# The second head's share of the softmax scaling goes from VectorE to GpSimd, in two attentions of a two-layer backbone block

## The chip, the cores and the metric

The kernel runs on one core of one Trainium2 chip. The metric is device time in microseconds (us), from the median of several runs. Traces come from one profiled execution; times in them count from the first instruction. TensorE is PE in the profile, VectorE is DVE, ScalarE is ACT, GpSimd is POOL and SyncE is SP.

## The reference, cut to what matters

The block works on 256 latent and 256 context tokens of width 1024, in two layers. In each layer the latent queries go through three kinds of attention; this is a cut of them, for one block of queries.

```python
s_loc = jnp.where(valid, einsum('..qd,..kd->..qk', qb, kb) * scale, NEG_INF)     # A: 8 heads, a mask and a sink
s_ctx = jnp.einsum('..qd,..kd->..qk', qb, kc) * scale
p = jax.nn.softmax(jnp.concatenate([s_loc, s_ctx, sk], axis=-1), axis=-1)
o = p[..., :nk] @ vb + p[..., nk:nk + L] @ vc

s = jnp.where(valid, s + bias, NEG_INF)                                          # B: 8 heads, a bias by position
p = jax.nn.softmax(jnp.concatenate([s, s_c], axis=-1), axis=-1)

p = jax.nn.softmax(s, axis=-1)                                                   # C: 4 heads of two maps each
a = (p[:, :, 0] - lam * p[:, :, 1])
```

Then the three results are projected, gated and merged, and a retrieval stage (PEER) picks 128 experts for each token and gathers their rows from memory.

## The kernel before

Each engine runs a program written out by hand; semaphores order them. The latent attention of layer `l` is `attention(l)` on TensorE (line 863), ScalarE (1518) and VectorE (2098). It has 24 steps: 12 units `u`, each for two tiles `qt` of 128 queries. A unit is a pair of heads in A (`u` 0 to 3, steps 0 to 7, "masked"), a pair of heads in B (`u` 4 to 7, steps 8 to 15, "biased"), and one head with its two maps in C (`u` 8 to 11, steps 16 to 23). `a` counts steps over the whole kernel, and buffers alternate by `a % 2`. A step has 512 keys for each of the pair's two rows of probabilities.

What a step does, in the names used below:

- **scores**, PE L877: the pair's scores into two PSUM banks. They wait until the exponentials of two steps earlier have read these banks (`exp_ready`).
- **maxima**, DVE L2117 to L2122: adds the mask or the bias to the scores (L2117), takes the maximum (L2118), in masked steps takes the sink in (L2120, L2121), and negates (L2122, `max_ready`).
- **exponentials**, ACT L1533 (in masked steps L1531 first), with their sums.
- **normalise**, DVE L2131 (the sink's share, masked steps only), L2132 (reciprocals of both sums), L2135 (scales the first head's 512 probabilities, `p0`) and L2136 (the second head's, `p1`), then `prob_ready`.
- **transposes**, PE L889: eight, four for each head. **probt copy**, ACT L1545. **values**, PE L911, a step later. **copy_y**, DVE L2146, two steps later.

TensorE's order in loop pass `n` is scores(n+2), transposes(n), values(n-1). VectorE's order in pass `i` is maxima(i+1), normalise(i), copy_y(i-2).

The bias of a biased step is a table of 128 x 512 words (256 KB), brought in by a DMA that GpSimd issues in `biases(l)` (L1867). There are two buffers for it: tile `b` of the layer's eight goes to buffer `b % 2`. The first two are issued before the attention; tile `b` from the third on waits for `max_ready` of the step that used tile `b - 2`, which has then been added:

```python
if b % 8 >= 2:
    back = [k for k, v in BIASED.items() if v == b - 2][0]
    pool.wait_ge(max_ready, back + 1)
u = b % 8
pool.dma_start(bias_l[l][:, b % 2, :, :], bias_in[l, u // 2, u % 2, :, :, :])\
```

Between `biases(0)` and `biases(1)` GpSimd issues the experts' gathers. Each attention stands between other stages on all the engines: TensorE's program calls it whole, after the projections and before the merge, and SyncE's ring of four weight loads (1 MB each) is filled while it runs.

Of the kernel before, what the change touches and what calls it, by code (L numbers as in the profile page):

```python
# [76 lines left out]
STEP0 = [0, CTX0 + len(CTX_STEPS)]  # L77
BIASED = {}
# [149 lines left out]
def build(nc, x_in, small_in, lambda_in, const_in_dram, rope_in, bias_in, stream_in, experts_in, out):  # L228
# [3 lines left out]
    ALU = mybir.AluOpType  # L232
# [4 lines left out]
    with ctx:  # L237
        def sb(name, shape, dt=fp32):
            return ctx.enter_context(nc.sbuf_tensor(name, shape, dt))

        def sem(name):
            return ctx.enter_context(nc.semaphore(name))
# [7 lines left out]
        stat = sb("stat", [P, 2, 12])  # L250
# [50 lines left out]
        def words(at, count):  # L301
            return big[:, at:at + count]
# [33 lines left out]
        def squarely(at):  # L336
            return words(at, 2048).rearrange("p (b m k) -> p b m k", b=2, m=2)

        prob_l = squarely(15872), squarely(8704)
        probt_l = squarely(17920), squarely(10752)  # L340
        bias_l = [words(at, 1024).rearrange("p (b m k) -> p b m k", b=2, m=2) for at in (22528, 20480)]
# [57 lines left out]
        bias_arrived = [sem(f"bias_arrived{i}") for i in range(2)]  # L399
# [3 lines left out]
        mod_row_copied = sem("mod_row_copied")  # L403
        mod_cols_done = sem("mod_cols_done")
        mod_cols_copied = sem("mod_cols_copied")
        mod_ready = sem("mod_ready")
        lam_dots = sem("lam_dots")
        lam_exps = sem("lam_exps")
# [14 lines left out]
        max_ready = sem("max_ready")  # L423
        exp_ready = sem("exp_ready")
        prob_ready = sem("prob_ready")
# [180 lines left out]
        def _(pe):  # L606
# [256 lines left out]
            def attention(l):  # L863
                steps = STEPS[l]

                def scores(n):
                    _, s, u, qt = steps[n]
                    a = STEP0[l] + n
                    q = UNIT_AT[("abc"[u // 4] + "q", u % 4)]
                    k = UNIT_AT[("abc"[u // 4] + "k", 0 if u < 4 else u % 4)]  # L870
                    if n >= 2:
                        pe.wait_ge(exp_ready, a - 1)
                    for m in range(2):
                        rows64 = slice(64 * m, 64 * m + 64)
                        query = feature(l, s, q)[rows64, qt * P:(qt + 1) * P]
                        for at, ks in enumerate([0, 1] if s == 0 else [1]):
                            last = mm(ps[:, 2 * (a % 2) + m, at * N_LAT:(at + 1) * N_LAT], query,  # L877
                                      feature(l, ks, k)[rows64, :], start=True, stop=True)
                    last.then_inc(scores_done, 1)

                def transposes(n):
                    _, s, u, qt = steps[n]
                    a = STEP0[l] + n
                    pe.wait_ge(prob_ready, a + 1)
                    if a >= 1:
                        pe.wait_ge(probt_copied, a)
                    for m in range(2 if u < 8 else 1):
                        for t in range(TT if s == 0 else 2):
                            last = nc.tensor.transpose(ps[:, 4 + m, t * P:(t + 1) * P],  # L889
                                                       prob_l[l][:, a % 2, m, t * P:(t + 1) * P], ident)  # L890
                    last.then_inc(probt_done, 1)

                def values(n):
                    _, s, u, qt = steps[n]
                    a = STEP0[l] + n
                    nt = TT if s == 0 else 2
                    pe.wait_ge(probt_copied, a + 1)
                    if a >= 2:
                        pe.wait_ge(y_copied, a - 1)
                    y = ps[:, 6 + a % 2, 0:P]  # L900
                    for m in range(2 if u < 8 else 1):
                        for t in range(nt):
                            tile = TT - nt + t
                            if u < 4:
                                v, at = value_tile(l, 0, tile)[:, 64 * m:64 * m + 64], slice(64 * m, 64 * m + 64)
                            elif u < 8:
                                c0 = 128 * (u - 4) + 64 * m
                                v, at = value_tile(l, 1, tile)[:, c0:c0 + 64], slice(64 * m, 64 * m + 64)
                            else:
                                v, at = value_tile(l, 2, tile)[:, 128 * (u - 8):128 * (u - 7)], slice(0, 128)  # L910
                            last = mm(y[at, :], v, probt_l[l][:, a % 2, m, t * P:(t + 1) * P],  # L911
                                      start=(t == 0), stop=(t == nt - 1))
                    last.then_inc(y_done, 1)

                pe.wait_ge(proj_copied, PROJ0[4] if l else PROJ0[1])
                pe.wait_ge(roped, (l + 1) * len(ROPED))
                pe.wait_ge(v_copied, V0[4] if l else V0[1])
                scores(0)
                scores(1)
                for n in range(len(steps)):  # L920
                    if n + 2 < len(steps):
                        scores(n + 2)
                    transposes(n)
                    if n >= 1:
                        values(n - 1)
                values(len(steps) - 1)
# [929 lines left out]

        @block.gpsimd
        def _(pool):
            def biases(l):
                for a, b in BIASED.items():  # L1860
                    if (a >= STEP0[1]) != (l == 1):
                        continue
                    if b % 8 >= 2:
                        back = [k for k, v in BIASED.items() if v == b - 2][0]
                        pool.wait_ge(max_ready, back + 1)
                    u = b % 8
                    pool.dma_start(bias_l[l][:, b % 2, :, :], bias_in[l, u // 2, u % 2, :, :, :])\  # L1867
                        .then_inc(bias_arrived[b % 2], 16)

            def gather(r):  # L1870
                for n in range(PICKS):
                    m = r * PICKS + n
                    if n % QUARTER == 0:
                        pool.wait_ge(index_ready, QUARTERS * r + n // QUARTER + 1)
                    if m >= SLOTS:
                        pool.wait_ge(row_used, (m - SLOTS) // 2 + 1)
                    nc.gpsimd.indirect_dma_start(  # L1877
                        out=rows[:, m % SLOTS, :], out_offset=None, in_=experts_in,
                        in_offset=bass.IndirectOffsetOnAxis(ap=index[:, r % 2, n:n + 1], axis=0))\
                        .then_inc(rows_in[m % SLOTS], 16)  # L1880
                    if r == 1 and n == 80:
                        pool.wait_ge(keys_done, 16)
                        pool.dma_start(rope_l[1], rope_in).then_inc(rope_in_sem, 16)

            pool.wait_ge(mod_row_copied, MOD_FIRST)
            pool.dma_start(rope_l[0], rope_in).then_inc(rope_in_sem, 16)
            biases(0)
            gather(0)
            gather(1)
            pool.wait_ge(x_ready, 48)  # L1890
            biases(1)
            gather(2)


        @block.vector
        def _(dve):
            v = nc.vector
            order = [0]

            def link(ins):  # L1900

                order[0] += 1
                ins.then_inc(dve_order, 1)
                dve.wait_ge(dve_order, order[0])
# [193 lines left out]
            def attention(l):  # L2098
                steps = STEPS[l]
                prob, bias, yt = prob_l[l], bias_l[l], yt_l[l]  # L2100
# [23 lines left out]
                def normalise(i):  # L2124
                    _, s, u, qt = steps[i]
                    a = STEP0[l] + i
                    nk = T if s == 0 else N_CTX
                    st = stat[:, a % 2, :]
                    dve.wait_ge(exp_ready, a + 1)
                    if u < 4:  # L2130
                        link(v.tensor_tensor(st[:, 4:6], st[:, 4:6], st[:, 6:8], ALU.add))  # L2131
                    link(v.reciprocal(st[:, 8:10], st[:, 4:6]))  # L2132
                    p0, p1 = prob[:, a % 2, 0, 0:nk], prob[:, a % 2, 1, 0:nk]
                    if u < 8:
                        v.tensor_scalar(p0, p0, st[:, 8:9], None, ALU.mult)  # L2135
                        v.tensor_scalar(p1, p1, st[:, 9:10], None, ALU.mult).then_inc(prob_ready, 1)  # L2136
                    else:
                        link(v.tensor_scalar(p1, p1, st[:, 9:10], lam[:, 8 + l:9 + l], ALU.mult, ALU.mult))
                        v.scalar_tensor_tensor(p0, p0, st[:, 8:9], p1, ALU.mult, ALU.add).then_inc(prob_ready, 1)
# [557 lines left out]
```

## Time and profile before

| | |
|---|---|
| median of 3 runs | 3066.49 us (3065.45 to 3068.71) |
| the profiled execution | 3064.86 us, its span 3063.0 us |
| TensorE busy | 2321.0 us (76%) |
| VectorE busy | 1862.3 us (61%) |
| ScalarE busy | 1232.7 us (40%) |
| GpSimd busy | 861.9 us (28%) |
| first latent attention | about 239 to 326 us |
| second latent attention | about 2118 to 2204 us |

The span is the time from the first to the last instruction, and the 1.9 us between it and the execution's own time lie around it. Busy shares are averages over stages with different limits, so for a change that touches two stages of some 86 us each, those stages have to be read on their own.

### The profile page before, as it was taken

To read this page: it belongs to the slowest core of one execution; us is meant where nothing else is said; L and a number is where in the kernel's file an instruction comes from. 1 tells how busy PE (TensorE), PEld (TensorE's weight loads), DVE (VectorE), ACT (ScalarE), POOL (GpSimd) and SP (SyncE) were. 2 spreads that over 40 slices of the span, in tenths; PEclk is the share of its full clock that TensorE was granted. 3 is DMA by queue.
4 is the path that set the end of the run, shared out by engine and by line. 5 is a ranking of instruction groups with operands and counts; after the bars stand their busy time and mean duration, and the time that the engine had idled before them with its cause. 6 is when DMAs were issued, how large, how long until landed. Compare 5 with 4: busy or idle time off the path is not lost.

```text
span 3063.0 us, 33317 instructions
## 1 busy us (share of the span) xinstructions
PE 2321.0 (76%) x11404; PEld 1344.8 (44%) x11404; DVE 1862.3 (61%) x4473; ACT 1232.7 (40%) x3357; POOL 861.9 (28%) x790
## 2 busy tenths in 40 slices
PE   6998998777779997856555778768998865555555
PEld 4787896444336653412111344237898521111111
DVE  3228645776565555479776554446854786666654
ACT  4216533345643324343444333244643343333333
POOL 0000002333233333334444434310000344444442
PEclk8999998989989998977777999879999977778777
DMA  6631346989999999999999999952153999999996
GB/s 270 233 124 35 111 163 247 413 348 421 421 421 417 420 421 405 421 365 381 420 421 421 403 421 421 421 216 105 34 181 126 390 387 421 421 421 422 422 422 271
DMA packets 139705, 1011.33 MB, mean 330 GB/s; under 512 B 15632, under 2 KB 15760, under 8 KB 17168
## 3 DMA queue, kind: packets, MB, share of 16 engines
q0 software_dynamic: 112032, 810.08, 64.2%
q1 hardware_dynamic: 27216, 196.45, 16.6%
q10 hardware_dynamic: 288, 2.69, 0.2%
q8 instruction: 90, 1.47, 0.2%
q14 instruction: 79, 0.65, 0.1%
HBM read 1008.10 MB, written 1.05 MB: 329 GB/s over the span
## 4 chain that ended last, share of the span: by engine, by line
PE 43%; DMA 31%; DVE 15%; ACT 6%; POOL 3%; issue 3%; ACTq 0%; POOLq 0%; SPq 0%; DVEq 0%
DMA att<-experts_in,att 29%; PE ps L1265 13%; DVE att L2457 5%; PE ps L611 4%; PE ps L613 4%; PE ps L612 4%; PE ps L1126 4%; POOL att L1877 3%; PE ps L1175 2%; PE ps L911 2%; DVE ring_lo L1924 2%; DMA ring<-stream_in 2%; ACT wt_hi L1372 1%; ACT att L1670 1%; PE ps L877 1%
## 5 line engine op out<-in xcount | busy, mean ns | idle before, releaser
L1265 PE MATMUL ps<-att 128*64 128x512 f32 x3072 | 976.2, 769 | 637.3 <-ACT att L1670 637.2
L1877 POOL DMA_INDIRECT att<-experts_in,att x768 | 851.5, 1109 | 1735.0 <-PE ps L1265 1145.5
L2457 DVE CUSTOM_DVE_ANT_0 att<-att 128x1024 f32<-128x1024 f32 x768 | 932.7, 1225 | 643.7 <-DMA att<-experts_in,att 639.8
L1265 PEld LDWEIGHTS ps<-att 128*64 128x64 f32 x3072 | 222.7, 161 | 1273.8 <-ACT att L1670 926.4
L1663 ACT ACTIVATE att<-att 128x1 f32<-128x1 f32 x768 | 154.6, 201 | 1006.0 <-DVE att L2457 1004.8
L1924 DVE TENSOR_TENSOR ring_lo<-ring,wt_hi 128x2048 fp32r<-128x2048 f32 x68 | 155.8, 2292 | 240.3 <-ACT wt_hi L1372 240.2
L1670 ACT ACTIVATE att<-const,att 128x64 f32<-128x64 f32 x768 | 267.1, 348 | 72.3 <-ACT att L1665 2.2
L1665 ACT ACTIVATE att<-att 128x1 f32<-128x1 f32 x768 | 226.1, 294 | 25.0
L1372 ACT ACTIVATE wt_hi<-ring 128x2048 fp32r<-128x2048 f32 x68 | 129.8, 1910 | 160.9 <-PE ps L613 86.5
L611 PE MATMUL ps<-h,wt_hi 128*128 128x256 f32 (+1 forms) x360 | 113.6, 316 | 14.1 <-DVE ring_lo L1924 7.6
L1867 POOL DMA_DIRECT2D att<-bias_in x16 | 8.9, 556 | 393.7 <-DVE stat L2122 373.6
L612 PE MATMUL ps<-h,wt_hi 128*128 128x256 f32 (+1 forms) x360 | 111.5, 310 | 0.0
L613 PE MATMUL ps<-h,ring_lo 128*128 128x256 f32 (+1 forms) x360 | 111.4, 309 | 0.0
L1126 PE MATMUL ps<-spare,ring 128*128 128x256 f32 x384 | 89.0, 385 | 0.0
L1188 PE MATMUL ps<-spare,ring 128*128 128x256 f32 x384 | 87.5, 383 | 0.0
L1126 PEld LDWEIGHTS ps<-spare,ring 128*128 128x128 f32 x384 | 72.5, 192 | 20.8 <-issue 8.1
L611 PEld LDWEIGHTS ps<-h,wt_hi 128*128 128x128 f32 x360 | 70.7, 196 | 24.1 <-DVE ring_lo L1924 13.2
L1188 PEld LDWEIGHTS ps<-spare,ring 128*128 128x128 f32 x384 | 71.5, 190 | 22.0 <-issue 13.0
L768 PE MATMUL ps<-att,ring 128*128 128x256 f32 x336 | 79.2, 389 | 0.0
L768 PEld LDWEIGHTS ps<-att,ring 128*128 128x128 f32 x336 | 62.9, 192 | 28.8 <-issue 20.9
L613 PEld LDWEIGHTS ps<-h,ring_lo 128*128 128x128 f32 x360 | 70.8, 197 | 2.9
L612 PEld LDWEIGHTS ps<-h,wt_hi 128*128 128x128 f32 x360 | 70.9, 197 | 2.7
(255 smaller groups left out, 3673.4 us busy)
## 6 DMA issues: line engine op xcount, KB each, us to landing
ring<-stream_in SPq DMA_DIRECT2D x183, 1024.0 KB, 8.2
att<-experts_in,att POOLq DMA_INDIRECT x768, 12.8
att<-bias_in POOLq DMA_DIRECT2D x16, 256.0 KB, 2.9
spare<-stream_in SPq DMA_DIRECT2D x3, 1024.0 KB, 7.1
x<-x_in ACTq DMA_DIRECT2D x1, 2048.0 KB, 8.6
out<-att SPq DMA_DIRECT2D x1, 1024.0 KB, 3.9
const<-const_in ACTq DMA_DIRECT2D x1, 576.0 KB, 10.7
att<-lambda_in SPq DMA_DIRECT2D x1, 256.0 KB, 9.7
```

The lines of the kernel that those rows point to most:

```text
L611: mm(dst, a[0], b[0], start=start, stop=False)
L612: mm(dst, a[0], b[1], start=False, stop=False)
L613: return mm(dst, a[1], b[0], start=False, stop=stop)
L1126: last = mm(ps[:, 2 + item % 6, 0:N_CTX], raw_slot(p0, b), src, start=(c == 0), stop=(c == count - 1))
L1188: last = mm(ps[:, pq_bank(r, u), 0:N_LAT], raw_slot(p0, u * DC + c), h2_plain[:, c, :], start=(c == 0), stop=(c == DC - 1))
L1265: last = mm(ps[HALF * s:HALF * (s + 1), d, :], diag[:, (m + s) % DIAGS, :], rows[:, (m + s) % SLOTS, D + 512 * d:D + 512 * (d + 1)], start ...
L1372: nc.scalar.activation(wt_hi[:, d % 2, :], ring[:, DENSE[d] % RING, :], ACT.Copy)\
L1665: nc.scalar.activation(acts[:, n:n + 1], acts[:, n:n + 1], ACT.Copy, scale=gates[:, r % 2, n:n + 1])\
L1670: nc.scalar.activation(diag[:, m % DIAGS, :], fold, ACT.Copy, scale=acts[:, n:n + 1])\
L1877: nc.gpsimd.indirect_dma_start(out=rows[:, m % SLOTS, :], out_offset=None, in_=experts_in, in_offset=bass.IndirectOffsetOnAxis(ap=index[:, ...
L1924: v.tensor_tensor(ring_lo[:, DENSE[d] % RING, :], ring[:, DENSE[d] % RING, :], wt_hi[:, d % 2, :], ALU.subtract)\
L2457: v.tensor_tensor_reduce(out=u_row, in0=u_row, in1=dup[:, n // HK, n % 2, :], scale=1.0, scalar=0.0, op0=ALU.mult, op1=ALU.add, accum_out= ...
```

## The change

In the masked and biased steps of both latent attentions (steps 0 to 15) VectorE scales only the first head's probabilities, and signals `prob_ready` after them. GpSimd waits for this signal and scales the second head's, in place, with the reciprocal that VectorE wrote, and signals a new semaphore, `second_scaled`. TensorE does its four transposes of the first head on `prob_ready` as before, and waits for `second_scaled` ahead of the other four. VectorE waits for `second_scaled` of two steps earlier before it overwrites the reciprocals. The context's attention and the C steps are as they were.

`biases(l)` on GpSimd has become `attention(l)`, in which the bias loads stand between the scalings: tile `b + 2` is issued after the scaling of the step that used tile `b`.

```diff
@@ tensor, attention(l).transposes
                     for m in range(2 if u < 8 else 1):
+                        if m:
+                            pe.wait_ge(second_scaled, 16 * l + n + 1)
                         for t in range(TT if s == 0 else 2):
@@ gpsimd
-            def biases(l):
-                for a, b in BIASED.items():
-                    if (a >= STEP0[1]) != (l == 1):
-                        continue
-                    if b % 8 >= 2:
-                        back = [k for k, v in BIASED.items() if v == b - 2][0]
-                        pool.wait_ge(max_ready, back + 1)
-                    u = b % 8
-                    pool.dma_start(bias_l[l][:, b % 2, :, :], bias_in[l, u // 2, u % 2, :, :, :])\
-                        .then_inc(bias_arrived[b % 2], 16)
+            def bias(b):
+                l, u = b // 8, b % 8
+                pool.dma_start(bias_l[l][:, b % 2, :, :], bias_in[l, u // 2, u % 2, :, :, :])\
+                    .then_inc(bias_arrived[b % 2], 16)
+
+            def attention(l):
+                bias(8 * l)
+                bias(8 * l + 1)
+                for n in range(16):
+                    a = STEP0[l] + n
+                    pool.wait_ge(prob_ready, a + 1)
+                    p1, sums = prob_l[l][:, a % 2, 1, :], stat[:, a % 2, 9:10]
+                    nc.gpsimd.tensor_scalar(p1, p1, sums, None, ALU.mult).then_inc(second_scaled, 1)
+                    if a in BIASED and BIASED[a] % 8 < 6:
+                        pool.wait_ge(max_ready, a + 1)
+                        bias(BIASED[a] + 2)
@@ vector, attention(l).normalise
+                    if i >= 2 and u < 8:
+                        dve.wait_ge(second_scaled, 16 * l + i - 1)
                     link(v.reciprocal(st[:, 8:10], st[:, 4:6]))
                     p0, p1 = prob[:, a % 2, 0, 0:nk], prob[:, a % 2, 1, 0:nk]
                     if u < 8:
-                        v.tensor_scalar(p0, p0, st[:, 8:9], None, ALU.mult)
-                        v.tensor_scalar(p1, p1, st[:, 9:10], None, ALU.mult).then_inc(prob_ready, 1)
+                        v.tensor_scalar(p0, p0, st[:, 8:9], None, ALU.mult).then_inc(prob_ready, 1)
```

Two places show how the instructions now stand. The first is GpSimd's program for the first latent attention. Before, from the rope table's load to the first gather of expert rows (`experts_in`):

```order
L1886 DMA att<-rope_in 128x512 [waits mod_row_copied]
L1867 DMA att<-bias_in 128x512 x2
L1867 DMA att<-bias_in 128x512 [waits max_ready] x6
L1877 DMA att<-experts_in,att 128x2048 [waits index_ready]
L1877 DMA att<-experts_in,att 128x2048 x7
```

With the change, from the same rope load to the third of the six later bias loads:

```order
L1895 DMA att<-rope_in 128x512 [waits mod_row_copied]
L1864 DMA att<-bias_in 128x512 x2
L1874 ISA
L1874 TENSOR_SCALAR att<-att,stat 128x512 [waits prob_ready] x9
L1864 DMA att<-bias_in 128x512 [waits max_ready]
L1874 TENSOR_SCALAR att<-att,stat 128x512 [waits prob_ready]
L1864 DMA att<-bias_in 128x512 [waits max_ready]
L1874 TENSOR_SCALAR att<-att,stat 128x512 [waits prob_ready]
L1864 DMA att<-bias_in 128x512 [waits max_ready]
```

Each later bias load now stands behind a scaling that waits for `prob_ready` of the step whose tile it replaces.

The second place is VectorE's program in the biased steps of the first attention, from one bias addition to the next but one. Before:

```order
L2117 TENSOR_TENSOR ps<-ps,att 128x2x256 [waits bias_arrived1,scores_done]
L2118 TENSOR_REDUCE stat<-ps 128x2 [waits dve_order]
L2122 TENSOR_SCALAR stat<-stat 128x2 [waits dve_order]
L2132 RECIPROCAL stat<-stat 128x2 [waits exp_ready]
L2135 TENSOR_SCALAR att<-att,stat 128x512 [waits dve_order]
L2136 TENSOR_SCALAR att<-att,stat 128x512
L2146 COPY att<-ps 128x128 [waits y_done]
L2117 TENSOR_TENSOR ps<-ps,att 128x2x256 [waits bias_arrived0,scores_done]
```

With the change:

```order
L2126 TENSOR_TENSOR ps<-ps,att 128x2x256 [waits bias_arrived1,scores_done]
L2127 TENSOR_REDUCE stat<-ps 128x2 [waits dve_order]
L2131 TENSOR_SCALAR stat<-stat 128x2 [waits dve_order]
L2143 RECIPROCAL stat<-stat 128x2 [waits second_scaled,exp_ready]
L2146 TENSOR_SCALAR att<-att,stat 128x512 [waits dve_order]
L2156 COPY att<-ps 128x128 [waits y_done]
L2126 TENSOR_TENSOR ps<-ps,att 128x2x256 [waits bias_arrived0,scores_done]
```

The second scaling is gone from between the first and the copy, the reciprocal has one wait more, and the bias addition of the next step but one follows the first scaling with only a copy between them.

## Rows read from the trace of the kernel before

**Rows 1.** Page, part 1: busy time of each engine, share of span, instructions.
```profile
PE 2321.0 (76%) x11404; PEld 1344.8 (44%) x11404; DVE 1862.3 (61%) x4473; ACT 1232.7 (40%) x3357; POOL 861.9 (28%) x790
```

**Rows 2.** Chain that ended last, by time, 250 to 292 us: start, us, what.
```profile
255.94 0.41 DVE att L2136
256.35 0.04 issue
256.39 1.09 PE ps L889 x8
...
275.85 1.51 PE ps L911 x16
277.36 1.07 PE ps L877 x8
278.43 1.02 PE ps L889 x8
```

**Rows 3.** Timeline, masked steps: start, us, instruction [idle before <-releaser].
```profile
256.45 0.69 DVE L2117 TENSOR_TENSOR ps<-ps,const 128x512 f32<-128x512 f32 x1
...
259.18 0.49 DVE L2135 TENSOR_SCALAR att<-att,stat 128x512 f32<-128x512 f32 x1
259.58 0.48 DVE L2136 TENSOR_SCALAR att<-att,stat 128x512 f32<-128x512 f32 x1
...
260.11 0.86 PEld L889 LDWEIGHTS ps<-const,att 128*128 128x128 f32 x8 [0.45 <-DVE att L2136]
...
260.17 0.69 DVE L2117 TENSOR_TENSOR ps<-ps,const 128x512 f32<-128x512 f32 x1
```

**Rows 4.** Timeline, biased steps of the first attention; the two bias additions are one step apart.
```profile
273.26 0.17 DVE L2122 TENSOR_SCALAR stat<-stat 128x2 f32<-128x2 f32 x1
...
273.68 1.14 PE L877 MATMUL ps<-att 64*128 64x256 f32 x8
273.73 0.54 POOL L1867 DMA_DIRECT2D att<-bias_in  x1 [3.07 <-DVE stat L2122]
273.94 0.55 DVE L2136 TENSOR_SCALAR att<-att,stat 128x512 f32<-128x512 f32 x1
...
274.88 0.70 DVE L2117 TENSOR_TENSOR ps<-ps,att 128x512 f32<-128x512 f32 x1 [0.19 <-PE ps L877]
...
277.14 0.48 DVE L2135 TENSOR_SCALAR att<-att,stat 128x512 f32<-128x512 f32 x1
...
278.49 0.70 DVE L2117 TENSOR_TENSOR ps<-ps,att 128x512 f32<-128x512 f32 x1 [0.20 <-PE ps L877]
```

**Rows 5.** Bias loads in the first attention, 200 to 310 us: durations; issue to landing.
```profile
L1867 POOL DMA_DIRECT2D att<-bias_in x6: 536/536/613, 270.0 to 288.2; - x6
...
DMA to landing us min/median/max: 2.8/2.9/3.0
```

**Rows 6.** The second scaling, and the nearest other operations of 128 x 512 or on GpSimd.
```profile
L2136 DVE TENSOR_SCALAR att<-att,stat x32: 478/481/554, 244.6 to 2176.0; 128x512 f32<-128x512 f32 x32
L1533 ACT ACTIVATE att<-ps,stat x96: 668/678/689, 241.7 to 2198.5; 128x512 f32<-128x512 f32 x96
L1877 POOL DMA_INDIRECT att<-experts_in,att x768 | 851.5, 1109 | 1735.0 <-PE ps L1265 1145.5
35.53 1.11 POOL L1867 DMA_DIRECT2D att<-bias_in  x2
```

**Rows 7.** Stretches, core 0: us, busy of PE, PEld, DVE, ACT, POOL, PEclk, DMA share, GB/s.
```profile
243.00:247.00 4.00, 3.81 (x16) 2.77 (x16) 3.57 (x10) 1.67 (x7) 0.00 (x0) 0.50 0.00 0
255.00:270.00 15.00, 14.76 (x130) 11.62 (x128) 14.31 (x42) 10.46 (x25) 0.00 (x0) 1.00 0.01 3
2830.00:2840.00 10.00, 5.41 (x18) 1.23 (x20) 7.69 (x21) 3.38 (x12) 4.67 (x4) 0.83 1.01 422
```

**Rows 8.** Timeline of TensorE: its pause at the first attention's head, and a late one.
```profile
243.19 2.09 PE L877 MATMUL ps<-att 64*128 64x256 f32 x8 [6.52 <-ACT att L1533]
...
2824.91 3.23 PE L1265 MATMUL ps<-att 128*64 128x512 f32 x8 [3.03 <-ACT att L1670]
```

More of the change, by code:

```diff
@@ L405, in build @@
         mod_cols_copied = sem("mod_cols_copied")
+        second_scaled = sem("second_scaled")
         mod_ready = sem("mod_ready")
@@ L1886, in _ @@
             pool.dma_start(rope_l[0], rope_in).then_inc(rope_in_sem, 16)
-            biases(0)
+            attention(0)
             gather(0)
@@ L1890, in _ @@
             pool.wait_ge(x_ready, 48)
-            biases(1)
+            attention(1)
             gather(2)
```

## The prediction

> **What bounds the kernel now.** I read the page's busy shares first [rows 1]. TensorE leads with 76% and GpSimd is idle for most of the span, but that is an average over all stages. The change touches 32 steps in two latent attentions of some 86 us each, so the next view was the chain of work that ended last, inside the first of them. The reader should see there that in the masked steps the chain is transposes, values, scores on TensorE, round and round, with a gap of 0.04 us for issue once a step and, at the start of the piece, VectorE's second scaling in front of it; in the biased steps it is TensorE alone, with no gap [rows 2]. So TensorE and VectorE are both nearly full here, and the third view, the timeline, has to say by how much.
>
> In the masked steps one mask addition follows the other after 260.17 - 256.45 = 3.72 us, VectorE has no idle time, and TensorE's weight loads for the transposes wait 0.45 us for L2136 [rows 3]. That is VectorE's own pace: its work sets 3.72. In the biased steps, which lack three small VectorE instructions, the distance is 278.49 - 274.88 = 3.61 us, and VectorE waits about 0.2 us for the scores [rows 4]. This is TensorE's pace: 1.02 transposes + 1.51 values + 1.07 scores, which is 3.60 by the chain [rows 2]. So VectorE has 0.11 us a step to give in the masked steps before TensorE stops it, and nothing to give in the biased ones.
>
> **What is removed.** L2136 takes 0.48 us, 32 times, 15 us of busy time [rows 6]; started one behind the other the scalings are 0.40 us apart [rows 3], which is what VectorE's queue really gives back, 12.8 us in all. By TensorE's floor only the masked steps can turn it into time: at most 0.11 us for each of 16 steps, 1.8 us for the kernel. Any gain ends there.
>
> **What is added: GpSimd's scaling, price G.** The trace has no arithmetic of this size on GpSimd. Below, the same operation on VectorE took 0.48 us; above, the nearest whole GpSimd instruction, issuing a gather, took 1.11; ScalarE's 128x512 activation, between them, took 0.68 [rows 6]. I take 0.80, midway between the ends and somewhat above the slowest 128x512 row, as this engine's other rows are the longest of the group; the ends stay for the range. The Trainium skill's GPSIMD Engine Reference, section 3 (Performance versus the Vector engine), gives 769 ns for a one-input loop over 512 elements and calls GpSimd the wrong engine for elementwise work; by that figure the sum below would be 0.4 us lower. To G comes GpSimd's reaction to a signal of VectorE: max_ready's instruction ends at 273.26 + 0.17 = 273.43 and the load starts at 273.73, 0.30 us later [rows 4].
>
> **Masked steps.** The scaling isn't beside VectorE's own, as `prob_ready` now comes behind `p0`: it is beside TensorE's first four transposes (0.51 of 1.02 us). The second four must wait for it. Follow one round over two steps: `prob_ready`(n); reaction and G and 0.05 to TensorE = 1.15; second transposes 0.51; values(n-1) 1.51; scores(n+3) until VectorE can add the mask 1.20 (273.68 to 274.88 [rows 4]); from mask addition to L2135 2.73 (256.45 to 259.18) and 0.49 for L2135 [rows 3] = `prob_ready`(n+2). Together 7.59 for two steps, 3.80 a step against 3.72: +0.08, for 7 steps a layer, +1.1 us in all. With G at 0.48 the round is 7.27, or 3.63, close to the floor of 3.61: -1.5 for 14 steps if it gets there. With G at 1.11 it is 3.95: +3.2. So this term is small with either sign.
>
> **Biased steps: the load is late.** This is the term that decides. Before, tile b+2 was issued once step a's bias was added and its maximum taken (`max_ready`), some 1.15 us before the next bias addition (273.73 to 274.88), and was wanted only at the one after that, 278.49; with 2.9 us to land [rows 5] it came at 276.6, 1.9 us early, and nothing waits. Now GpSimd first waits for `prob_ready`(a). In VectorE's order this comes after maxima(a+1), and the very next thing but a copy is maxima(a+2), which wants tile b+2. The load can't have been issued when it is wanted. From the bias addition of step a+1 to that of step a+2:
>
> - to L2135: 277.14 - 274.88 = 2.26, and 0.48 for it [rows 4]
> - GpSimd's reaction 0.30 [rows 4], G 0.80
> - from the scaling's end to the load's start: between 0 (two loads stand back to back at 1.11 us [rows 6]) and another 0.30; I take 0.10, nearer to the back-to-back row, as `max_ready` is long there
> - issue to landing 2.90 [rows 5]
> - VectorE's reaction 0.05, like TensorE's to VectorE (the issue of 0.04 from 256.35 to 256.39 [rows 2])
>
> The sum is 6.89 us a step, against 3.61: +3.28. The round closes on itself: the addition that waited is followed by the next `prob_ready`, and that by the next load. It holds for tiles 3 to 8 of each layer, that is six steps, twice: 12 x 3.28 = +39.4 us. The Trainium skill's DMA: Bandwidth & Descriptors, under Anatomy of one DMA (SWDGE), has a load from GpSimd take a fixed 2.0 us, mostly the wait until the last byte is confirmed, and bytes at 436 GB/s; that would be an estimate of 2.6 us for 256 KB and a sum 3.6 us lower, but the row measures 2.9 and goes into the sum. What is queued behind the waiting addition is all of maxima and normalise, and through `prob_ready` TensorE's transposes and values, so nothing is made up elsewhere; SyncE's ring is full by then and the DMA engines are idle (a share of 0.01 [rows 7]), so a longer attention delays all that follows by its own length.
>
> **What costs nothing.** VectorE's new wait ahead of the reciprocal is for a scaling two steps old, issued a whole period before. The additional instruction of GpSimd (ISA) stands ahead of the first scaling, between 36.6 us, where the first loads are issued, and the first scaling near 245 us [rows 6]; even some tens of us lie under that idle stretch. After the last biased step the order is the old one. TensorE's clock: it has 3.61 us of work in 6.89, 52%. In a later stretch with 5.41 of 10 us busy the granted clock is 0.83, in the attention at full pace 1.00, and behind the pause of 6.52 us at its head 0.50, so 1.2 instead of 2.4 GHz [rows 7, 8]. The late loads hide a slower TensorE: even at 1.2 GHz throughout it would need 7.2 us a step, 0.3 more than the load allows. I put nothing in the sum, and up to 4 us (12 x 0.3) in the range.
>
> **Sum.** 39.4 + 1.1 = +40.5 us on the profiled execution's 3064.9, 3105.4. The median shown stands 1.6 higher: 3107.
>
> **The rivals.**
> *GpSimd is much slower than any row suggests*, say G = 2.0: the biased steps take 8.09 (+4.48 each, 53.8) and the masked ones (7.59 + 1.20) / 2 = 4.40 (+0.68 each, 9.5), +63, 3130. For it: a GpSimd instruction that only issues a gather takes 1.11; against it: both 128x512 rows are under 0.7. Chance 0.12.
> *The bias isn't late*, and masked steps fall to TensorE's pace: not slower. Its price is the 1.8 us above, 3065. It decides at the point where a load lands within 3.61 - (2.26 + 0.48 + 0.30 + 0.80 + 0.10 + 0.05) = -0.38 us of its issue, so even an instant transfer would be late by my reading. It needs a fault in that reading: `prob_ready` far ahead of where the order has it. 0.03.
> *The stalls slow TensorE's clock so that it, not the load, sets the biased steps*, and the low clock is carried into the C steps: +4 for the 12 steps, and two recoveries like that at the attention's head, where the first stretch at 0.50 did half of its work in 4 us, 2 us each: 3107 + 8 = 3115. For it, the 0.50 after a pause; against it, the 0.83 with pauses of 3.03 us, about as long as those to come (6.89 - 3.61 = 3.28) [rows 7, 8]. 0.10.
> My forecast has 0.75.
>
> **Range and chances.** Low: G 0.48, no gap, landing 2.8 [rows 5] gives 6.37 a step, 12 x 2.76 = 33.1, less 1.5: 3098. High: G 1.11, gap 0.30, landing 3.0 gives 7.50, 12 x 3.89 = 46.7, plus 3.2: 3116. With a share of the clock rival and of a slow G: 3096 to 3122. A measurement of this kernel tells about 0.2% (6 us) from no change. Slower by more than that is the forecast, both slow rivals and nearly any mixture: 0.96; within: 0.03; faster: 0.01, as no term reaches 6 us.
>
> **What would show it.** Right: VectorE's bias addition waits some 3 us, twelve times, and is released by a DMA; bias additions lie 6.9 us apart in the middle of the biased steps; GpSimd's scaling takes about 0.8; mask additions lie 3.8 apart; C steps and other stages as before. Wrong: bias additions at 3.6 apart, a scaling over 1.2 us, or a time that comes from outside the two attentions.

## The result, and the profile after

The changed kernel takes 3120.49 us in the median of 4 runs (3116.95 to 3123.49), the kernel before 3065.97 beside it (3062.10 to 3068.71). The ratio is 1.0178, with a 95% interval of 1.0161 to 1.0196: slower by some 54 us. The prediction said 3107, in a range of 3096 to 3122. The profiled execution took 3116.95 us with a span of 3115.1, 52.1 more than before.

The page's busy shares, beside [rows 1], show how little they say about such a loss. This is their row after the change:

```profile
PE 2332.4 (75%) x11404; PEld 1350.8 (43%) x11404; DVE 1850.0 (59%) x4441; ACT 1232.5 (40%) x3357; POOL 920.3 (30%) x822
```

VectorE lost 32 instructions and 12.3 us of busy time, GpSimd gained 32 and 58.4, and no engine became the bound of the whole. The loss is waiting. The two new waits, in the views of the line that loads the bias and of the line that scales on GpSimd (count, shortest, median and longest ns; the indented rows are who waited for it, in us, and how often):

```profile
L1864 POOL DMA_DIRECT2D att<-bias_in x16: 556/581/607, 35.6 to 2220.8; - x16
...
  DVE ps L2126: 55.0, 12
...
DMA to landing us min/median/max: 2.9/3.0/9.9
```

```profile
L1874 POOL TENSOR_SCALAR att<-att,stat x32: 1553/1565/1569, 243.9 to 2228.8; 128x512 f32<-128x512 f32 x32
...
  PEld ps L892: 23.2, 23
  PE ps L892: 16.9, 20
```

VectorE's bias addition (L2126 now) waits for the DMA exactly 12 times, 55.0 us in all, where it waited for none before. TensorE waits for the scaling ahead of its second transposes. And the scaling takes 1.565 us, 1.565/0.481 = 3.3 times what it took on VectorE [rows 6].

The chain that ended last shows one round of the biased steps, from one bias addition to the next (start, us, what); it answers to the lower half of [rows 2], which was TensorE alone:

```profile
280.13 0.71 DVE ps L2126
280.87 1.23 DVE stat L2127
...
282.40 0.50 DVE att L2146
282.90 0.10 issue
283.00 1.51 POOL att L1874
284.51 2.97 DMA att<-bias_in
...
287.57 0.71 DVE ps L2126
...
290.34 0.10 issue
290.44 1.51 POOL att L1874
291.95 4.11 DMA att<-bias_in
```

The timeline has the wait that ends this second load:

```profile
296.15 0.70 DVE L2126 TENSOR_TENSOR ps<-ps,att 128x512 f32<-128x512 f32 x1 [5.62 <-DMA att<-bias_in]
```

TensorE is gone from this stretch of the chain. A round is 287.57 - 280.13 = 7.44 us: 2.27 to L2146, 0.50 for it, 0.10 of GpSimd's reaction, 1.51 from the scaling's start to the load's, 2.97 of load and 0.09 up to the addition. Where a load took 4.11 the round took 8.58. Before, it was 3.61 [rows 4].

The timeline of the masked steps, beside [rows 3]:

```profile
255.42 0.49 DVE L2146 TENSOR_SCALAR att<-att,stat 128x512 f32<-128x512 f32 x1
...
256.00 1.56 POOL L1874 TENSOR_SCALAR att<-att,stat 128x512 f32<-128x512 f32 x1 [3.04 <-DVE att L2146]
...
256.19 0.66 PE L892 MATMUL ps<-const,att 128*128 128x128 f32 x4
...
256.32 0.70 DVE L2126 TENSOR_TENSOR ps<-ps,const 128x512 f32<-128x512 f32 x1 [0.21 <-PE ps L878]
...
257.62 0.66 PE L892 MATMUL ps<-const,att 128*128 128x128 f32 x4 [0.77 <-POOL att L1874]
...
260.92 0.70 DVE L2126 TENSOR_TENSOR ps<-ps,const 128x512 f32<-128x512 f32 x1 [0.80 <-PE ps L878]
```

The second four transposes start 0.06 us after the scaling ends, and what stands behind them on TensorE (values, scores) brings the next mask addition 4.60 us after this one; the one before came after 3.62. In the mean of two that is 4.11 against 3.72.

Adding up by the starts of VectorE's additions and of the last copy_y, first plus second attention, in us:

| | before | after | difference |
|---|---|---|---|
| steps 0 to 9, first addition to tenth | 32.14 + 32.14 | 34.49 + 34.45 | +4.7 |
| the six late loads, tenth addition to sixteenth | 21.64 + 21.63 | 45.65 + 46.01 | +48.4 |
| from there to the last copy_y | 32.98 + 32.98 | 33.52 + 36.12 | +3.7 |
| both attentions | 173.5 | 230.2 | +56.7 |
| all the rest of the span | 2889.5 | 2884.9 | -4.6 |

The last row isn't put down to the change: in the nine kernels profiled here it lies between 2880.9 (experiment 1, whose profiled run took 3067.69 us against its median of 3080.80) and 2893.8 (experiment 6), in no order that follows the edits. That is why attentions are compared below by their own length, and kernels by their ratios.

### The profile page after: what moved, and what is told of

Read it like the earlier page. It is cut to its first block, busy times and chain, and to the rows that moved or that the text cites. A ratio compares the mean times of both kernels' runs of the same rounds, so it can differ in the third digit from the quotient of the medians.

```text
span 3115.1 us, 33347 instructions
## 1 busy us (share of the span) xinstructions
PE 2332.4 (75%) x11404; PEld 1350.8 (43%) x11404; DVE 1850.0 (59%) x4441; ACT 1232.5 (40%) x3357; POOL 920.3 (30%) x822
## 4 chain that ended last, share of the span: by engine, by line
PE 39%; DMA 32%; DVE 16%; ACT 6%; POOL 4%; issue 3%; ACTq 0%; POOLq 0%; SPq 0%; DVEq 0%
DMA att<-experts_in,att 30%; PE ps L1268 12%; DVE att L2467 6%; PE ps L612 4%; PE ps L614 4%; PE ps L613 4%; PE ps L1129 4%; POOL att L1886 3%; PE ps L1178 2%; DMA ring<-stream_in 2%; DVE ring_lo L1933 1%; ACT wt_hi L1375 1%; DVE stat L2127 1%; DMA att<-bias_in 1%; ACT att L1673 1%
## 5 line engine op out<-in xcount | busy, mean ns | idle before, releaser
L1874 POOL TENSOR_SCALAR att<-att,stat 128x512 f32<-128x512 f32 x32 | 50.0, 1562 | 397.2 <-DVE att L2146 397.2
L892 PE MATMUL ps<-const,att 128*128 128x128 f32 x320 | 56.4, 309 | 44.9 <-DVE att L2146 21.9
L1536 ACT ACTIVATE att<-ps,stat 128x512 f32<-128x512 f32 x96 | 64.9, 682 | 43.9 <-DVE stat L2131 43.9
L612 PEld LDWEIGHTS ps<-h,wt_hi 128*128 128x128 f32 x360 | 70.6, 196 | 23.4 <-DVE ring_lo L1933 12.6
```

Of the source, the lines that this page charges most:

```text
L612: mm(dst, a[0], b[0], start=start, stop=False)
```

## The experiments

**1. The load ahead of its own step's scaling.** If the position of the load is the cost, moving it should give most of it back.

```diff
                 for n in range(16):
                     a = STEP0[l] + n
+                    if a in BIASED and BIASED[a] % 8 < 6:
+                        pool.wait_ge(max_ready, a + 1)
+                        bias(BIASED[a] + 2)
                     pool.wait_ge(prob_ready, a + 1)
                     p1, sums = prob_l[l][:, a % 2, 1, :], stat[:, a % 2, 9:10]
                     nc.gpsimd.tensor_scalar(p1, p1, sums, None, ALU.mult).then_inc(second_scaled, 1)
-                    if a in BIASED and BIASED[a] % 8 < 6:
-                        pool.wait_ge(max_ready, a + 1)
-                        bias(BIASED[a] + 2)
```

> The changed kernel, but on GpSimd each bias load stands ahead of its step's scaling and waits for max_ready alone, as before the change; GpSimd still scales all second heads. Theory (the load issued behind prob_ready and the scaling is late): the DMA waits ahead of the bias additions vanish, bias additions come to about (0.25 + 1.56 + 0.06 + 0.51 + 1.51 + 1.20 + 2.26 + 0.49) / 2 = 3.9 us apart in the mean of two, set by TensorE's wait for the second scaling; an attention takes about 91.7 us against 86.8 before and 113.7 to 116.6 changed, and the kernel about 3076 us. Rival (GpSimd's slow scaling itself is the cost, wherever the load stands): bias additions stay at 7.6 us apart and the kernel near 3120.

Measured: 3080.80 us in the median, ratio 1.0054 (1.0035 to 1.0073); the attentions take 92.3 and 92.7 us against 86.8 before and 113.7 and 116.6 changed. The waits for the DMA fell from 12 to 3 and from 55.0 us to 4.3, so the rival is out. (Line numbers shift by a few with each edit: in this kernel the scaling on GpSimd is L1877.) Three waits were left because in time the load doesn't stand where the program seems to put it. Its timeline on GpSimd:

```profile
274.09 1.55 POOL L1877 TENSOR_SCALAR att<-att,stat 128x512 f32<-128x512 f32 x1 [1.32 <-DVE att L2146]
275.60 0.58 POOL L1864 DMA_DIRECT2D att<-bias_in  x1
278.44 1.55 POOL L1877 TENSOR_SCALAR att<-att,stat 128x512 f32<-128x512 f32 x1 [2.26 <-DVE att L2146]
```

The load starts as the scaling of the step *before* ends, 275.60: VectorE does maxima(a) ahead of normalise(a-1), so `max_ready`(a) comes before the scaling of a-1 is even released, and the load sits through it. Landing about 3.0 us after its start it is some half a microsecond early; the three that are late took 3.7 to 4.2 us.

**2. The late load alone.** GpSimd does no scaling at all here.

```diff
                         pool.wait_ge(max_ready, back + 1)
+                        pool.wait_ge(prob_ready, back + 1)
```

> The kernel before, VectorE scales both heads, and only one thing is changed: the bias load on GpSimd waits for prob_ready of its step besides max_ready. Theory (late load): each bias addition waits for the DMA, 2.26 + 0.40 + 0.48 + 0.20 + 3.06 = 6.4 us apart, +2.8 us for 12 steps, +33 us, kernel near 3099. Rival (GpSimd's scaling is what costs): no change, 3066.

Measured: 3103.82 us, ratio 1.0127 (1.0102 to 1.0152); attentions 105.6 and 105.2 us, +37.2 in all; the masked steps are unchanged at 32.12 us. The bias additions of its timeline lie 6.76 us apart in the mean of twelve, not 6.4:

```profile
282.57 0.48 DVE L2137 TENSOR_SCALAR att<-att,stat 128x512 f32<-128x512 f32 x1
...
283.61 0.54 POOL L1868 DMA_DIRECT2D att<-bias_in  x1 [6.11 <-DVE att L2137]
...
286.64 0.70 DVE L2118 TENSOR_TENSOR ps<-ps,att 128x512 f32<-128x512 f32 x1 [3.38 <-DMA att<-bias_in]
```

The miss is in GpSimd's reaction: from the end of L2137 (VectorE's second scaling in this kernel) at 283.05 to the load 0.56 us, where I had put 0.20. The rival, by which nothing would change, is out: one wait on the wrong signal costs 37 us with all arithmetic where it was.

**3. GpSimd in the masked steps only.** This isolates the wait of the second transposes.

```diff
@@ tensor
-                        if m:
-                            pe.wait_ge(second_scaled, 16 * l + n + 1)
+                        if m and u < 4:
+                            pe.wait_ge(second_scaled, 8 * l + n + 1)
@@ vector
-                        v.tensor_scalar(p0, p0, st[:, 8:9], None, ALU.mult).then_inc(prob_ready, 1)
+                        last = v.tensor_scalar(p0, p0, st[:, 8:9], None, ALU.mult)
+                        if u >= 4:
+                            last = v.tensor_scalar(p1, p1, st[:, 9:10], None, ALU.mult)
+                        last.then_inc(prob_ready, 1)
@@ gpsimd (and VectorE's wait for second_scaled, now for 2 <= i < 10)
-                    pool.wait_ge(prob_ready, a + 1)
-                    p1, sums = prob_l[l][:, a % 2, 1, :], stat[:, a % 2, 9:10]
-                    nc.gpsimd.tensor_scalar(p1, p1, sums, None, ALU.mult).then_inc(second_scaled, 1)
+                    if n < 8:
+                        pool.wait_ge(prob_ready, a + 1)
+                        p1, sums = prob_l[l][:, a % 2, 1, :], stat[:, a % 2, 9:10]
+                        nc.gpsimd.tensor_scalar(p1, p1, sums, None, ALU.mult).then_inc(second_scaled, 1)
```

> GpSimd scales the second head in the masked steps only; in the biased steps VectorE scales both and the loads are issued as before the change. Theory (the second transposes wait for a scaling of 1.56 us): mask additions alternate and take 4.1 us in the mean of two against 3.72, +2.3 us for each attention, nothing changes in the biased steps, kernel +4.7 us, near 3071. Rival (VectorE is relieved and TensorE's wait is hidden): 3.6 us apart, 3064.

Measured: 3072.41 us, ratio 1.0022 (1.0009 to 1.0034). Steps 0 to 9 take 34.46 and 34.45 us, +2.3 in each attention as expected. Against what I had written, the stretch from the tenth addition to the sixteenth grew by 0.7 and 1.3 us, and this comes of its first step, which took 4.35 and 5.08 us. That step stands behind the scaling of step 7 in two ways. In the first attention its addition waited 0.80 us for TensorE's scores, which stood behind step 7's second transposes; the load was in time. In the second it waited 1.53 us for the load, which had started only as step 7's scaling ended (2155.99) and took 4.0 us.

**4. No second scaling.** The most that a free GpSimd could give.

```diff
-                        v.tensor_scalar(p0, p0, st[:, 8:9], None, ALU.mult)
-                        v.tensor_scalar(p1, p1, st[:, 9:10], None, ALU.mult).then_inc(prob_ready, 1)
+                        v.tensor_scalar(p0, p0, st[:, 8:9], None, ALU.mult).then_inc(prob_ready, 1)
```

> The kernel before without the second head's scaling in masked and biased steps (that part of the computation is left out), so what a free GpSimd would give at best. Theory (TensorE is full at 3.6 us a step): mask additions 3.61 us apart instead of 3.72, biased steps unchanged at 3.61, 1.5 to 1.8 us less in all, kernel near 3064.5. Rival (VectorE sets the pace throughout): 0.4 us less in all 32 steps, 12.8 us less, 3053.

Measured: 3062.05 us, ratio 0.9985 (0.9973 to 0.9998); the attentions take 85.83 us each, 1.85 us less in all. From the tenth addition to the sixteenth it is 21.64 us in both, what it was to a hundredth. Two mask additions of its timeline:

```profile
254.00 0.70 DVE L2117 TENSOR_TENSOR ps<-ps,const 128x512 f32<-128x512 f32 x1 [0.20 <-PE ps L877]
...
257.61 0.70 DVE L2117 TENSOR_TENSOR ps<-ps,const 128x512 f32<-128x512 f32 x1 [0.20 <-PE ps L877]
```

They are 3.61 apart, and VectorE now waits 0.20 us for the scores in masked steps too, as it did in the biased ones [rows 4]; TensorE is busy for 15.00 of the 15 us from 253 to 268. That is TensorE's floor. The rival, 12.8 us less, lies outside the interval, whose ends are 0.6 and 8.3 us less, and the attentions rule it out by themselves. What the medians differ by beyond the 1.85 us lies outside the attentions.

**5. Half of the columns on GpSimd.**

```diff
-                    p1, sums = prob_l[l][:, a % 2, 1, :], stat[:, a % 2, 9:10]
+                    p1, sums = prob_l[l][:, a % 2, 1, 0:256], stat[:, a % 2, 9:10]
```

> The changed kernel, but GpSimd scales only the first 256 of the second head's 512 probabilities (the other 256 stay unscaled, a part of the computation left out). Theory (GpSimd's time goes by the element, some 2.8 ns each over about 0.15 us fixed): the scaling takes 0.85 us, bias additions lie 7.44 - 0.71 = 6.7 us apart, mask additions (8.22 - 0.71) / 2 = 3.75 in the mean, attention about 106 to 108 us, kernel near 3108. Rival (about 1 us of it is fixed): 1.3 us, 7.2 us apart, near 3115.

Measured, in a single run: 3105.48 us; attentions 107.3 and 107.9. The scaling takes 0.922 us (with 7, below, 0.602 for 128 columns):

```profile
L1874 POOL TENSOR_SCALAR att<-att,stat x32: 913/922/927, 239.7 to 2218.7; 128x256 f32<-128x256 f32 x32
```

From 256 to 512 columns the time grows by 0.643 us, 2.51 ns each, and from 128 to 256 by 0.320, 2.50 ns each; 0.28 us is fixed. The price is by the element. It isn't VectorE's work beside it that makes it: in the changed kernel VectorE works beside the scaling in the masked steps and is idle for most of it in the late rounds, and all 32 scalings take between 1.553 and 1.569 us. Bias additions at 6.7 to 7.2 us apart (8.0 where a load was slow, twice) and mask additions at 3.79 in the mean follow it.

**6. Each load ahead of the scaling of the step before.** After 1, this is the position that the order on VectorE asks for.

```diff
-                for n in range(16):
+                for n in range(17):
                     a = STEP0[l] + n
-                    pool.wait_ge(prob_ready, a + 1)
-                    p1, sums = prob_l[l][:, a % 2, 1, :], stat[:, a % 2, 9:10]
-                    nc.gpsimd.tensor_scalar(p1, p1, sums, None, ALU.mult).then_inc(second_scaled, 1)
                     if a in BIASED and BIASED[a] % 8 < 6:
                         pool.wait_ge(max_ready, a + 1)
                         bias(BIASED[a] + 2)
+                    if n >= 1:
+                        pool.wait_ge(prob_ready, a)
+                        p1, sums = prob_l[l][:, (a - 1) % 2, 1, :], stat[:, (a - 1) % 2, 9:10]
+                        nc.gpsimd.tensor_scalar(p1, p1, sums, None, ALU.mult).then_inc(second_scaled, 1)
```

> GpSimd scales all second heads as in the change, but each bias load now stands ahead of the scaling of the step before, so that it is issued on max_ready with nothing in front of it, as before the change. Theory (load and scaling add up, each on its own): what is left is the wait of the second transposes, bias additions 3.85 to 3.95 us apart in the mean, no wait on a DMA over 1 us, attention 91.5 to 92.5 us, kernel 3077. Rival (GpSimd's load and scaling are in each other's way wherever they stand): waits on the DMA stay, attention 95 us or more, kernel 3085.

Measured: 3079.70 us in the median of 12, against 3068.82 of before, ratio 1.0033 (1.0022 to 1.0044); attentions 92.0 and 92.6 us. The bias additions lie 4.0 us apart in the mean, 0.1 above what I had written, and no wait on a bias load is left. The load starts and GpSimd goes on to the scaling (L1878 here; VectorE's scaling of the first head is L2147, its `max_ready` L2132):

```profile
276.20 0.62 POOL L1864 DMA_DIRECT2D att<-bias_in  x1 [2.20 <-DVE stat L2132]
276.85 1.58 POOL L1878 TENSOR_SCALAR att<-att,stat 128x512 f32<-128x512 f32 x1
279.81 0.58 POOL L1864 DMA_DIRECT2D att<-bias_in  x1 [1.39 <-DVE stat L2132]
280.44 1.57 POOL L1878 TENSOR_SCALAR att<-att,stat 128x512 f32<-128x512 f32 x1
```

The second pair shows where the 0.1 comes from. VectorE's scaling ended at 280.12 (279.63 + 0.49), and GpSimd's started not 0.10 but 0.32 us later, as the load's own 0.58 us of issuing lay in between.

So the two costs come apart. GpSimd's scaling with timely loads costs +11.1 us in the attentions (184.6 against 173.5), and the late loads on top of it +45.7 (230.2 against 184.6). How the loss is shared out depends on the order: the late loads alone cost +37.2 (experiment 2), and the two alone add up to 48.3 of the 56.7. The rest comes of their standing one behind the other, as each late round also holds the scaling, 7.64 us against 6.76 in the mean. Against experiment 1 the better place of the load brought little, 184.6 us against 185.0 in the attentions, and their ratios, 1.0033 and 1.0054, don't differ beyond their intervals.

**7. A version meant to beat the one before.** In the masked steps alone GpSimd takes the last quarter of the second head's row, and TensorE waits for it ahead of its eighth transpose.

```diff
@@ against experiment 3, tensor
-                        if m and u < 4:
-                            pe.wait_ge(second_scaled, 8 * l + n + 1)
                         for t in range(TT if s == 0 else 2):
+                            if m and t == 3 and u < 4:
+                                pe.wait_ge(second_scaled, 8 * l + n + 1)
@@ gpsimd
-                        p1, sums = prob_l[l][:, a % 2, 1, :], stat[:, a % 2, 9:10]
+                        p1, sums = prob_l[l][:, a % 2, 1, 384:512], stat[:, a % 2, 9:10]
@@ vector
-                        if u >= 4:
-                            last = v.tensor_scalar(p1, p1, st[:, 9:10], None, ALU.mult)
+                        if u < 4:
+                            p1 = prob[:, a % 2, 1, 0:384]
+                        last = v.tensor_scalar(p1, p1, st[:, 9:10], None, ALU.mult)
```

> A version made to beat the one before: in the masked steps GpSimd scales only the last 128 of the second head's 512 probabilities, VectorE the first 384, and TensorE waits for GpSimd ahead of the last transpose only; biased steps as before the change. Theory (TensorE's floor of 3.61 us, GpSimd under 0.6 us for 128 columns and hidden behind seven transposes): mask additions 3.61 to 3.65 us apart against 3.72, at best 1 us less in each attention, 85.9 to 86.4 us, kernel within 0.1% of before. Rival (a fixed part of GpSimd's time comes back as a wait): mask additions over 3.72 us apart, attention above 86.8.

Measured: 3066.39 us in the median of 12 against 3068.82, ratio 0.9991 (0.9982 to 1.0000), which is no difference that this measurement can tell. By its trace, mask additions lie 3.66 us apart, a little above what I had written, and steps 0 to 9 take 31.94 and 31.83 us instead of 32.14. Nothing waits for GpSimd's scaling. But the second attention lost more than it had gained to one load: a bias addition stood at [1.24 <-DMA att<-bias_in], and the attention took 87.30 us. That load took 4.3 us, and it started late too:

```profile
2150.72 0.60 POOL L1875 TENSOR_SCALAR att<-att,stat 128x128 f32<-128x128 f32 x1 [2.81 <-DVE att L2150]
2151.27 0.60 POOL L1864 DMA_DIRECT2D att<-bias_in  x1
```

Its `max_ready` had come at 2149.52, so with the 0.30 us of [rows 4] it could have started at 2149.82; it sat through step 7's scaling. Started then, and as slow, it would by estimate have landed at 2154.1, before the addition was due (2155.67 - 1.24 = 2154.43). So the rule of this case bit once more, in the version meant to avoid it; the quarter row with experiment 6's place for the loads was not run.

## Why the prediction was right, and where its sizes were off

**What bounds the kernel.** Right. That TensorE's floor is 3.61 us, so that VectorE's relief can give at most 1.8 us, was the claim most easily doubted; experiment 4 gave 1.85 us.

**The late load.** Right in place, count and sign: 12 waits, released by the DMA, with each round closing on the next; experiments 2 and 6 show it from both sides, by adding it alone and by taking it alone away. Its size was low, 6.89 us a round against (45.65 + 46.01) / 12 = 7.64. By terms, in the mean of the twelve: L2146 and the way to it 2.79 (mine 2.74); reaction 0.11 (0.30); scaling up to the load's start 1.51 (0.80 + 0.10); from there to the addition 3.23 (2.95), of which ten lie at 3.05 in the mean and two at 4.08 and 4.20. The measured terms add up to 7.64. Twelve times the difference of 0.75 is 9.0 us, +48.4 against +39.4.

**The price of GpSimd's scaling** is the term that was mis-sized: 1.565 us, above the upper end of 1.11 that I drew from its nearest row. An instruction that issues a gather says nothing of arithmetic over 512 columns; I had no row, and the bound from the others on 128x512 was a hope. The Trainium skill's figure (GPSIMD Engine Reference, section 3) of 769 ns, which had seemed to support 0.80, is not what this operation takes here either: the measurement is twice it, and decides. By the page's figure the whole sum would have been 0.6 us lower, not 0.4, as the masked steps carry the price too. The rival with G = 2.0, given a chance of 0.12, lay nearer than the forecast both in price (0.44 off against 0.77) and in time (3130 is 9.5 us off 3120.49, 3107 is 13.5). And a scaling over 1.2 us stood in the prediction as a sign of being wrong: this sign came true. What it speaks against is the price; the waits, their releaser and their number are as forecast. With the measured 1.565 and nothing else changed the prediction's own sum gives 12 x 4.05 + 6.4 = +54.9, so 3121.

**Masked steps.** The round was right: with the measured 0.10, 1.56 and 0.06 in my sum, (1.72 + 0.51 + 1.51 + 1.20 + 2.73 + 0.49) / 2 = 4.08 against 4.11 measured. With the price too low the term came out as +1.1 instead of +4.7 (experiment 3: +4.6 of it alone).

**The last two biased steps.** The sum had no term behind the last late load, and the C steps were to be as before. In the first attention that stretch took 33.52 us against 32.98. It isn't the clock, which was granted at 0.97 and then 1.00 there: experiment 6, with no late load and the clock at 1.00, has 33.52 and 33.53, and experiment 2, with late loads and no scaling on GpSimd, 32.68 and 32.68. So these 0.5 us an attention come with GpSimd's scaling of the last biased steps.

**The clock.** Called a rival with a tenth, up to +8; it was there once. It didn't set the late rounds, as the DMA ended all twelve waits. But in the second attention the stretch behind the last late load took 36.12 us, 2.60 more than in the first. Its stretches, in the form of [rows 7]:

```profile
2200.00:2223.00 23.00, 15.38 (x96) 11.62 (x92) 8.56 (x18) 7.41 (x15) 6.28 (x6) 0.78 0.12 34
2223.70:2232.00 8.30, 4.95 (x28) 3.62 (x25) 4.80 (x10) 3.81 (x9) 3.12 (x2) 0.70 0.00 0
2232.00:2240.00 8.00, 8.00 (x64) 6.18 (x65) 5.44 (x12) 3.79 (x9) 0.00 (x0) 0.89 0.01 2
2240.00:2260.00 20.00, 16.83 (x132) 13.70 (x128) 17.28 (x38) 12.04 (x29) 0.00 (x0) 1.00 0.00 1
```

Before, the granted clock was 1.00 in the matching stretches. Behind the last stall of the second attention TensorE came back at the lower of its two levels (1.2 GHz) for part of 16 us, with nothing late to hide it. The same matmuls, in the second attention and in the first:

```profile
2229.25 2.88 PE L914 MATMUL ps<-att 128*64 128x128 f32 x16
...
323.48 1.58 PE L914 MATMUL ps<-att 128*64 128x128 f32 x16
```

Beside these values, the scores behind them took 1.98 us against 1.14 and the second transposes ahead of them 1.12 against 0.66: 1.30 + 0.84 + 0.46 = 2.60, which is the whole difference. Late loads don't bring it each time: neither the first attention nor experiments 2 and 5 lost time there. That the clock is the cause of these 2.6 us is read from the trace; no run tested it alone.

**Sum.** +9.0 for the late loads, +3.6 for the masked steps and +3.7 for the tail make 16.3 us more than my 40.5, which is the 56.7 of the table but for rounding; the stages outside took 4.6 less in the profiled execution, which no run explains. The medians' difference is 54.5 us. That 3120.49 lies inside the range owes something to luck. The price of the scaling lay above its upper bound of 1.11, and the high sum made of such bounds, 3116, was passed; the range reached 3122 only by the share given to the two slow rivals. The stages outside happened to take 4.6 us less, and in the round a reaction put 0.19 us too long stood against a load's way put 0.28 too short. The mechanism was right, and the price was not.

**What costs nothing.** VectorE's wait ahead of the reciprocal ended no idle time of its own in the trace, and the new ISA instruction shows as a pool configuration at 36.7 us, under GpSimd's idle stretch.

## What to carry to other kernels

When an engine that issues transfers is given work, look at its queue first: each load behind the new work waits for the new work's signal. Here this cost 37 us without any work on GpSimd, and 46 of 57 with the scaling in the same round, while the scaling with its loads in time cost 11. Place a load by the order in which its signals *arrive* (here `max_ready` of a step comes ahead of `prob_ready` of the one before), not by the step it belongs to in the program. And ask the neighbour's floor before relieving a full engine: VectorE was full, but TensorE stood 0.11 us behind it, so that 15 us of work taken away were worth 1.85. A load that stands behind even a short piece of new work loses its margin: in experiment 7 a scaling of 0.60 us was enough, once a slow load came.

## What had not been expected of the hardware

- GpSimd's one-input scaling of 128 partitions takes 0.602, 0.922 and 1.565 us for 128, 256 and 512 columns: 0.28 us and 2.5 ns a column, against 0.48 us for 512 on VectorE.
- GpSimd starts a scaling 0.10 us after VectorE's signal, but a load 0.30 us after `max_ready` [rows 4] and 0.56 us after `prob_ready` (experiment 2). Behind a scaling the load starts with no gap, 1.51 us after the scaling's start.
- A load of 256 KB on otherwise idle DMA engines takes 2.9 to 3.0 us from issue to landing, but now and then 4.0 to 4.3: in five of the nine kernels one or two of the twelve later loads did (experiment 7's took 4.3), while in the kernel before the slowest of them took 3.6. Whatever is later by less than the margin is hidden until such a one comes.
